# Relu feed-forward of an fp32 two-block transformer: token-major up-products and a VectorE transpose of the squared activations

## What was changed

Blocks 1 to 7 are computed token-major like block 0: `relu_up` does 48 products of 512 columns for each. All eight blocks, block 0 too, are squared token-major and then transposed on VectorE by `relu_turn`: sixteen instructions, each on 32 partitions and 2 x 4 x 32 elements, from `act_f` to a new tile `relu_T`. ScalarE then makes the high part of the whole block in one instruction (128 x 1024) and VectorE the low part in another, and the down-products of a block wait for that one instruction. The eight TensorE transposes of block 0 are gone. In VectorE's program `relu_turn(i)` stands between the squares and `lo(v + 5)`, and `relu_turn(0)` ahead of `lo(ff + 5)`; `relu_low(i)` stands where the low parts of the halves stood.

```diff
-    order += [("ff", 0, tb) for tb in range(TB)]
...
+    (relu_T,) = lay(named["fE_lo"] + 16 * SEQ, ("relu_T", [P, 4, SEQ]))
...
@@ -820,54 +820,21 @@
         pe.wait_ge(p_in, 16)
         turn(("p",), [p_sb[:, tb, k * P:(k + 1) * P] for k in range(2) for tb in range(TB)])
 
-        def relu_tall(i):
+        def relu_up(i):
 
             u = U0["ff"] + 2 + 4 * (i - 1)
             for j in range(2):
-                pe.wait_ge(lo_ready, u + j + 1)
-                for f in range(4):
-                    b, half = f // 2, f % 2
-                    if j == 0 and half == 0 and i > 1:
-                        pe.wait_ge(up_out, 2 * (i - 1) + b + 1)
-                    for t in range(4):
-                        at, kt = t * HALF + f * P, 4 * j + t
-                        hi, lo = w_hi[(u + j) % HI_SLOTS][:, at:at + P], w_lo[(u + j) % RAW_SLOTS][:, at:at + P]
-                        for m, (w, a) in enumerate(((hi, hA[0]), (hi, hA[1]), (lo, hA[0]))):
-                            mm = pe.matmul(up(b)[:, half * SEQ:(half + 1) * SEQ], w, a[:, kt, :],
-                                           start=(j, half, t, m) == (0, 0, 0, 0), stop=(j, t, m) == (1, 3, 2),
-                                           skip_group_check=True)
-                    if (j, f) == (1, 1):
+                for tb in range(TB):
+                    if j == 0 and i > 1:
+                        pe.wait_ge(up_out, 2 * (i - 1) + tb + 1)
+                    mm = products([up(tb)[:, :]], hA, 4 * j, 4, tb, u + j, HALF, j == 0, j == 1)
+                    if j and tb == 0:
                         mm.then_inc(up_done, 1)
                 mm.then_inc(unit_used, 1)
-                if (i, j) == (1, 0):
-                    ff_turn("ff", 0, 2, HALF)
-
-        def relu_wide(i):
-
-            u = U0["ff"] + 2 + 4 * (i - 1)
-            for j in range(2):
-                pe.wait_ge(lo_ready, u + j + 1)
-                for f in range(4):
-                    if j == 0:
-                        pe.wait_ge(up_out, 2 * (i - 1) + (f // 2 if i > 2 else min(f, 1)) + 1)
-                    out = bank[4 + f]
-                    for t in range(4):
-                        at, kt = t * HALF + f * P, 4 * j + t
-                        hi, lo = w_hi[(u + j) % HI_SLOTS][:, at:at + P], w_lo[(u + j) % RAW_SLOTS][:, at:at + P]
-                        pe.matmul(out[:, :], hi, hA_both[:, kt, :, :], start=(j, t) == (0, 0), stop=(j, t) == (1, 3),
-                                  skip_group_check=True)
-                        mm = pe.matmul(out[:, 0:SEQ], lo, hA[0][:, kt, :], start=False, stop=(j, t) == (1, 3),
-                                       skip_group_check=True)
-                    if (j, f) == (1, 1):
-                        mm.then_inc(up_done, 1)
-                mm.then_inc(unit_used, 1)
 
         def relu_down(i, tb, j):
 
-            if i == 0:
-                turned(("ff", 0, tb))
-            else:
-                pe.wait_ge(f_ready, 2 * (i - 1) + j + 1)
+            pe.wait_ge(f_ready, i + 1)
             if i == j == 0:
                 acc_free("ff", tb)
                 pe.wait_ge(up_out, 2)
@@ -877,7 +844,7 @@
 
         last = DFF // HALF - 1
         for i in range(1, last + 1):
-            relu_wide(i) if i > 1 else relu_tall(i)
+            relu_up(i)
             for j in range(2):
                 for tb in range(TB):
                     mm = relu_down(i - 1, tb, j)
@@ -1308,17 +1275,9 @@
             step_ready(i, tb, U0["ff"] + 1 + (4 * i - 2 if i else 0), 3 * r, 12 * r)
             act.activation(act_r[:, tb, :], up(tb, i)[:, :], ACT.Relu).then_inc(act_ready, 1)
 
-        def wide_low(i, b):
-            step_ready(i, b, U0["ff"] + 4 * i - 1)
-            for f in range(2):
-                r = act.activation(act_r[:, b, f * SEQ:(f + 1) * SEQ], bank[4 + 2 * b + f][:, SEQ:2 * SEQ], ACT.Copy)
-            r.then_inc(act_ready, 1)
-
-        def tall_split(i):
-            for b in range(2):
-                act.wait_ge(up_out, 2 * i + b + 1)
-                act.activation((fT, fE)[i % 2][0][:, 2 * b:2 * b + 2, :],
-                               act_f[:, b, :].rearrange("p (k t) -> p k t", t=SEQ), ACT.Copy).then_inc(f_hi, 1)
+        def relu_split(i):
+            act.wait_ge(relu_turned, i + 1)
+            act.activation((fT, fE)[i % 2][0][:, :, :], relu_T[:, :, :], ACT.Copy).then_inc(f_hi, 1)
 
         relu(0, 0)
         hi(U0["ff"] + 4)
@@ -1329,13 +1288,12 @@
             v = U0["ff"] + 2 + 4 * (i - 1)
             hi(v + 3)
             if i == 1:
-                for tb in range(TB):
-                    split(("ff", 0, tb))
+                relu_split(0)
             hi(v + 4)
-            for b in range(2):
-                relu(i, b) if i == 1 else wide_low(i, b)
+            for tb in range(TB):
+                relu(i, tb)
             hi(v + 5)
-            tall_split(i)
+            relu_split(i)
             hi(v + 6)
 
         def ple_copy(tb):
@@ -1827,36 +1785,35 @@
         square(0, 1)
         split(("p",))
 
-        def wide_square(i, b):
-
-            vec.wait_ge(act_ready, 2 * i + b + 1)
-            for f in range(2):
-                c = slice(f * SEQ, (f + 1) * SEQ)
-                s = vec.tensor_tensor(act_r[:, b, c], bank[4 + 2 * b + f][:, 0:SEQ], act_r[:, b, c], ALU.add)
-            link(s)
-            vec.scalar_tensor_tensor(out=act_f[:, b, :], in0=act_r[:, b, :], scalar=0.0, in1=act_r[:, b, :],
-                                     op0=ALU.max, op1=ALU.mult).then_inc(up_out, 1)
-
-        def tall_split(i):
-            for b in range(2):
-                vec.wait_ge(f_hi, 2 * (i - 1) + b + 1)
-                hi, dst = (t[:, 2 * b:2 * b + 2, :] for t in (fT, fE)[i % 2])
-                vec.tensor_tensor(dst, act_f[:, b, :].rearrange("p (k t) -> p k t", t=SEQ), hi.bitcast(f32), ALU.subtract)\
-                   .then_inc(f_ready, 1)
+        def relu_turn(i):
+
+            vec.wait_ge(up_out, 2 * i + 2)
+            whole = act_f[:, :, :].rearrange("p t (k j f) -> p t k j f", j=4, f=32)
+            there = relu_T[:, :, :].rearrange("p k (t a c) -> p t k a c", a=4, c=32)
+            for a in range(4):
+                for j in range(4):
+                    t = vec.transpose(there[32 * j:32 * j + 32, :, :, a, :], whole[32 * a:32 * a + 32, :, :, j, :])
+            t.then_inc(relu_turned, 1)
+
+        def relu_low(i):
+
+            vec.wait_ge(f_hi, i + 1)
+            hi, dst = (t[:, :, :] for t in (fT, fE)[i % 2])
+            vec.tensor_tensor(dst, relu_T[:, :, :], hi.bitcast(f32), ALU.subtract).then_inc(f_ready, 1)
 
         for i in range(1, DFF // HALF):
             v = U0["ff"] + 2 + 4 * (i - 1)
+            if i == 1:
+                relu_turn(0)
             lo(v + 3)
             if i == 1:
-                for tb in range(TB):
-                    split(("ff", 0, tb))
+                relu_low(0)
             lo(v + 4)
-            if i > 1:
-                vec.wait_ge(f_ready, 2 * (i - 1))
-            for b in range(2):
-                square(i, b) if i == 1 else wide_square(i, b)
+            for tb in range(TB):
+                square(i, tb)
+            relu_turn(i)
             lo(v + 5)
-            tall_split(i)
+            relu_low(i)
             lo(v + 6)
         lo(U0["pg"])
         vec.wait_ge(rs2_ready, 1)
```

More of the change, by code:

```diff
@@ L338, in two_blocks @@
     acc_done, acc_out = sem("acc_done"), sem("acc_out")
-    f_hi, f_ready = sem("f_hi"), sem("f_ready")
+    relu_turned, f_hi, f_ready = sem("relu_turned"), sem("f_hi"), sem("f_ready")
     up_done, act_ready, up_out = sem("up_done"), sem("act_ready"), sem("up_out")
```

## The program it belongs to

```python
h2 = rms_norm(x, g_mlp[i])                                        # 256 x 1024
x = x + jnp.square(jax.nn.relu(h2 @ w_ff1[i])) @ w_ff2[i]         # w_ff1 1024 x 4096, w_ff2 4096 x 1024
gate_p = jax.nn.sigmoid(rms_norm(x, g_ple[i]) @ w_ple_gate[i])
x = x + gate_p * (p[i] @ w_ple[i])                                # p 256 x 256, w_ple 256 x 1024
```

## The kernel as it stood

| what | value |
|---|---|
| time, median of 3 (lowest to highest) | 989.23 us (989.2 to 989.52) |
| profiled execution: span from first to last instruction (its only recorded time) | 987.5 us |
| TensorE (PE) busy | 980.2 us, 99% of the span |
| PE weight loads (PEld) busy | 822.2 us, 83% |
| VectorE (DVE) busy | 594.7 us, 60% |
| ScalarE (ACT) busy | 499.4 us, 51% |
| PE in the chain of waits that ended last | 99% |
| PE's waits for other engines, sum over the span | 1.5 us, one wait |
| mean granted TensorE clock | 0.999 of 2.4 GHz |
| VectorE: low part of one 128 x 2048 weight unit, mean | 2264 ns |
| ScalarE: high part of one unit, mean | 1894 ns |

### Its profile

How to read it: one execution, slowest core, us unless ns; L and a number is a source line. 1 busy time by engine, 2 the same in 40 slices (tenths; PEclk the granted TensorE clock), 3 DMA queues, 4 the chain that set the end, 5 groups by cost and what they waited for, 6 DMA issues and landing times.

```text
span 987.5 us, 13371 instructions
## 1 busy us (share of the span) xinstructions
PE 980.2 (99%) x5000; PEld 822.2 (83%) x5000; DVE 594.7 (60%) x847; ACT 499.4 (51%) x707; POOL 65.6 (7%) x97
## 2 busy tenths in 40 slices
PE   9999999999999999999999999999999999999997
PEld 7989888888889888888888888888887788888886
DVE  6646655478666555665775545446758875455544
ACT  7444555744365444444684444435648664343433
POOL 4101000020020000000120000000203020000000
PEclk9999999999999999999999999999999999999999
DMA  9754554434465555544566555544654245555531
GB/s 345 253 177 165 171 171 161 154 129 171 171 224 198 197 187 188 196 179 168 180 213 200 184 184 199 174 145 134 218 174 147 86 172 196 187 180 202 171 127 43
DMA packets 98726, 175.71 MB, mean 178 GB/s; under 512 B 5920, under 2 KB 54128, under 8 KB 98672
## 3 DMA queue, kind: packets, MB, share of 16 engines
q1 hardware_dynamic: 97024, 171.53, 50.3%
q0 software_dynamic: 1344, 3.19, 1.2%
q10 hardware_dynamic: 304, 0.27, 0.1%
HBM read 173.91 MB, written 1.05 MB: 177 GB/s over the span
## 4 chain that ended last, share of the span: by engine, by line
PE 99%; issue 0%; DVE 0%; ACT 0%; POOL 0%; POOLq 0%; ACTq 0%
PE bank L523 76%; PE bank L644 6%; PE bank L857 5%; PE bank L537 4%; PE bank L859 2%; PE bank L836 1%; PE bank L582 1%; PE bank L581 1%; PE bank L593 1%; PE bank L991 1%; PE bank L678 0%; PE bank L1053 0%; PE bank L595 0%; PE bank L594 0%; PE bank L613 0%
## 5 line engine op out<-in xcount | busy, mean ns | idle before, releaser
L1570 DVE TENSOR_TENSOR w_lo<-raw,w_hi 128x2048 fp32r<-128x2048 f32 (+1 forms) x159 | 359.2, 2264 | 223.3 <-ACT w_hi L1128 223.2
L523 PE MATMUL bank<-w_hi,hA 128*128 128x512 f32 (+1 forms) x1368 | 431.6, 392 | 0.0
L1128 ACT ACTIVATE w_hi<-raw 128x2048 fp32r<-128x2048 f32 (+1 forms) x162 | 306.1, 1894 | 178.3 <-PE bank L523 133.2
L523 PEld LDWEIGHTS bank<-w_hi,hA 128*128 128x128 f32 x1368 | 255.4, 188 | 51.3 <-issue 0.6
L523 PE MATMUL bank<-w_lo,hA 128*128 128x512 f32 (+1 forms) x684 | 259.8, 387 | 0.0
L523 PEld LDWEIGHTS bank<-w_lo,hA 128*128 128x128 f32 x684 | 128.6, 188 | 25.0
L523 PE MATMUL bank<-w_hi,fT_hi 128*128 128x512 f32 x232 | 71.9, 391 | 0.0
L523 PE MATMUL bank<-w_lo,fT_hi 128*128 128x512 f32 x232 | 71.5, 390 | 0.0
L523 PE MATMUL bank<-w_hi,fT_lo 128*128 128x512 f32 x232 | 71.5, 389 | 0.0
L857 PE MATMUL bank<-hA,w_hi 128*128 128x512 f32 x192 | 68.0, 398 | 0.0
L1135 ACT ACTIVATE fT_hi<-bank 128x256 fp32r<-128x256 f32 (+1 forms) x46 | 15.9, 391 | 86.2 <-PE bank L537 86.2
(11 more groups left out here) (306 smaller groups left out, 1086.6 us busy)
## 6 DMA issues: line engine op xcount, KB each, us to landing
raw<-in_w_in SPq DMA_DIRECT2D x74, 512.0 KB, 4.4
raw<-in_w_ff SPq DMA_DIRECT2D x64, 512.0 KB, 4.1
raw<-in_ffn_w_gate SPq DMA_DIRECT2D x44, 512.0 KB, 3.6
raw<-in_ffn_w_up SPq DMA_DIRECT2D x44, 512.0 KB, 4.5
raw<-in_ffn_w_down SPq DMA_DIRECT2D x44, 512.0 KB, 4.0
raw<-in_w_out SPq DMA_DIRECT2D x16, 512.0 KB, 4.1
raw<-in_w_branch_diff SPq DMA_DIRECT2D x8, 512.0 KB, 3.7
raw<-in_w_branch_ret SPq DMA_DIRECT2D x8, 512.0 KB, 4.2
```

The source lines that it names most:

```text
L523: mm = pe.matmul(o, a, w, start=first and t == 0 and m < len(outs), stop=last and t == n - 1 and m >= len(todo) - len(outs))
L1128: act.activation(w_hi[u % HI_SLOTS][:, 0:w], raw[u % RAW_SLOTS][:, 0:w], ACT.Copy).then_inc(hi_ready, 1)
L1570: vec.tensor_tensor(w_lo[u % RAW_SLOTS][:, 0:w], raw[u % RAW_SLOTS][:, 0:w], w_hi[u % HI_SLOTS][:, 0:w].bitcast(f32), ALU.subtract).then_i ...
```

## Measured

The edit cost 0.54% of the run time.

| kernel | median, us | ratio to before, 95% interval |
|---|---|---|
| before | 989.31 | |
| after | 995.17 (993.89 to 995.38, 4 runs) | 1.0054, 1.0042 to 1.0067 |

The changed kernel is slower by 5.9 us (995.17 - 989.31), half a per cent. Its profiled execution took 995.38 us, with a span of 993.6. That lies above the range that was forecast, 986.7 to 993.

The account below looks back on a forecast made before the run. TensorE was taken to bound the stretch: 3.9 us saved against 3.3 us of new waits gave -0.6 us, no change that matters. Predicted 988.7 us, range 986.7 to 993.

Parts of the forecast that it names:

- two new waits: TensorE waits for VectorE at blocks 0 and 7: about 1.6 us and about 1.7 us, 3.3 together.
- The saving: TensorE's products and block 1's removed transposes: 6 x 0.36 to 0.42 and about 1.5 us, 3.9 us, all on the path.
- Where the waits fall: Both ends of the stage: block 0's turn to low part ready at 309.2; block 7's chain through the w_ple unit, 12.5 us.
- The second wait: Block 7, before the w_ple product: VectorE's jobs end at 12.5 us, up-products 10.9 us ahead; a wait of about 1.7.
- the middle blocks: Blocks 1 to 6: the added VectorE turn fits, since its result is wanted some 22 us later.
- the transpose: Each VectorE instruction of 256 elements: 0.33 to 0.36 us, sixteen making 5.5 us a block.
- The strongest case for the other side: Transposes under one element per cycle, say 0.5 us each: both waits grow by 2.5 us, about 993.5 us; slower 0.28.

## Afterwards

### Why the prediction was wrong

The kernel before took 989.3 us and the changed one 995.2. The forecast was 988.7 with a range up to 993: a saving of 3.9 us in TensorE's products, against two new waits of 1.6 and 1.7 us at the two ends of the stage.

**Main cause.** VectorE's turn of a block takes 7.2 us, and at two places nothing covers it. Ahead of block 0's down-products TensorE loses 3.30 us and ahead of the `w_ple` product 3.67 us, and after each of these waits its granted clock is at the lower level (0.54 and 0.53 of full on average), so that the next eight products take 3.4 us instead of 1.8, 3.2 us more in the two places. Together that is 10.1 us against a saving of 4.3. With one plain copy in place of the turn in those two blocks alone, the kernel took 985.1 us: all of the loss is there.

**The saving: right.** The estimate was that 48 products of 512 columns take 10.9 us for a block where 32 pairs of 512 and 256 columns took 11.3, and that block 1 without TensorE's transposes gains 1.5 us, 3.9 us in all. The trace after shows 10.88 us, and the kernel with a copy in place of the two end turns is 4.3 us below the kernel before (2.8 to 6.0 by the interval).

**Where the waits fall: right.** The forecast named the two places and the chains of VectorE jobs: turn, weight unit and low part for block 0; squares, turn, weight unit, low part and `w_ple` unit for block 7. The trace shows these jobs in this order, back to back from the turn on, and TensorE starting 0.05 and 0.15 us after the end of the last. The second wait was put at 1.7 us, where the forecast's own terms, 12.5 less 10.9, give 1.6. In the middle blocks no wait arose, as said: 32 transposes in place of 16 in two of them left the waits as they were.

**The term that was mis-sized: the transpose.** It was priced at 0.33 to 0.36 us from two neighbouring subtractions on 128 partitions, at 1.05 ns per element and 0.06 us per instruction. It took 0.448 us. The elements were priced right, though the two subtractions alone give only the sum of both parts: the lengths of transposes of 256 and 128 elements differ by 0.133 us, 1.04 ns for each. What was taken for granted is the overlap. Of the two subtractions one lasts 0.68 us and the second adds only 0.60, because it begins before the first has ended; four transposes on all 128 partitions overlapped too and began 0.33 to 0.37 us apart. In the change each transpose writes another group of 32 partitions than the one before it, and each began only when that had ended, after 0.448 us. Two halves in a row on the same groups did overlap. The turn was counted at 5.5 us and took 7.2: that is 1.7 us at each of the two places, and it makes 3.3 us of a wait of 1.6; in the second, the other 0.4 us are small excesses of the other jobs and 0.15 us from the end of the last to TensorE's start. The strongest case for the other side had named a dearer transpose, at 0.5 us each, and stood at 993.5 us (its own terms give 993.7). Its price was near, but by another mechanism, slower elements, which the traces don't bear out; and it too came out low, for the next reason.

**The term that was missing: the clock after a wait.** The sum counted a wait as its own length. The granted clock in the eight products behind each wait was 0.53 to 0.54, and they cost 1.57 and 1.59 us more than at full clock. With 14 and 16 useless products put into the two waits, VectorE's work untouched, the clock stayed at 1.00 behind both places and the kernel took 992.4 us instead of 995.2: 2.8 us are the clock's. Whether waits of 1.6 us, as forecast, would have lowered it no run shows. The section "Part 1: The HAM clock gate" of the Trainium skill's page "TensorE: Matmul & The Clock Gate" says that "the default state is throttled, and activity releases the throttle"; this trace agrees, with 0.53 to 0.54 in the eight products behind each wait and 1.00 after them.

**The sum with both mended:** 989.3 - 4.3 + 3.3 + 3.7 + 3.2 = 995.2 us, which is what was measured. The waits and slow products are read from the changed kernel's trace, the 4.3 us from the kernel with the copies. With block 0 alone turned on TensorE again, the kernel took 991.4 us: 3.3 and 1.6 us saved, 0.9 us of TensorE's transposes back, expected 991.2.

### What to carry to other kernels

When work goes from the bottleneck engine to one with room, look at the first and the last block of the pipeline, where the cover of a whole block in flight is missing, and add up the other engine's queue there job by job. Price a series of instructions by the spacing of their starts in a series like it, and see whether each begins before the one ahead has ended: here the same 256 elements cost 0.33 us where neighbours overlap and 0.448 where each writes another group of partitions and they don't. If there is no such row, work out at which price the balance tips: by the forecast's own sum, -0.6 us at 0.34 us each and 32 instructions at the two ends, 0.36 us each was break-even. A wait of 3.3 to 3.7 us on TensorE cost about half as much again in the products behind it, in the profiled executions (with one such wait left, the time varied by 2.6 us between executions); the granted clock by windows shows that, and the busy share doesn't.

### What the runs showed of the hardware

- VectorE instructions in a row overlapped when they used the same partitions, and did not when each wrote another group of 32 partitions. Transposes of 256 fp32 elements per partition: on 32 partitions, groups changing, 0.436 us long and 0.448 from start to start; on 128 partitions 0.445 for the first and 0.33 to 0.37 from start to start. Halves of 128 elements: the second began 0.24 us after the first on the same groups, and the next pair 0.27 us later, after its end. Copies on changing groups: 0.284 long, 0.298 from start to start.
- An element of an fp32 transpose took 1.04 ns on 32 partitions (0.436 against 0.303 us for 256 and 128 elements) and on 128 partitions (1.247 against 0.445 us for 1024 and 256). The Trainium skill's page "Vector Engine (DVE) Microarchitecture Reference", section 3.8, says that the transposing array is "pipelined to sustain one element per cycle per lane"; the trace agrees in that a transpose's element costs no more than the 1.05 ns of a subtraction's.
- A turn of a 128 x 1024 block in sixteen pieces on changing groups took 7.2 us. One transpose instruction over the same elements took 1.25, but its result was not the turned block.
- Waits of 3.3 and 3.7 us left TensorE at the lower clock for the next eight products of 512 columns, 3.4 us (ten products after such a wait in another kernel); with the waits filled by products it stayed at the full clock over the same stretches.
- Pairs of a 512-column and a 256-column product take 0.353 us, where one and a half 512-column products at 0.2266 would take 0.340: 768 columns in two unequal products cost 4% more than in the even form. About half of that shows in the kernel before: in block 1 three products of 256 columns took 0.36 us, 0.120 each, more than half of 0.2266. Where the rest goes was not tried.
